# A decoder trunk on eight cores: where x lies, when the even layers' output projection runs, and where the sample blocks stand

**Profiler page.** The page is one execution under the profiler, slowest core; times in us unless marked ns, Lnnn a source line. Parts: engine busy times, 40 slices in busy tenths (PEclk is TensorE's granted clock), DMA queues, the critical chain, the costliest instruction groups (busy, mean ns, idle before and its releaser), DMA issues.

```text
span 2486.7 us, 63690 instructions; the slowest of 8 cores (2456.7 to 2486.7 us)
## 1 busy us (share of the span) xinstructions
PE 1942.9 (78%) x23499; PEld 1152.5 (46%) x23499; DVE 1348.4 (54%) x2669; ACT 1257.1 (51%) x2597; POOL 357.6 (14%) x466
## 2 busy tenths in 40 slices
PE   2687777877887869878778778787777776887797
PEld 1444544554545634434334454455455465343343
DVE  1366565546556327656456656555555552575565
ACT  2566565646566415552246656573656552465223
POOL 0022222222122100000001212222122110000000
PEclk9898999978998879999889988897888897998899
DMA  7110000200001154434451000020010023542506
GB/s 168 44 18 19 2 2 15 41 27 19 3 2 36 29 161 145 126 55 37 85 177 30 19 2 2 11 45 27 2 19 2 2 38 81 196 135 72 64 16 209
DMA packets 80257, 135.85 MB, mean 55 GB/s; under 512 B 23504, under 2 KB 35024, under 8 KB 76368
## 3 DMA queue, kind: packets, MB, share of 16 engines
q1 hardware_dynamic: 73904, 94.79, 12.3%
q0 software_dynamic: 6048, 36.98, 9.7%
HBM read 126.69 MB, written 42.04 MB: 68 GB/s over the span
## 4 chain that ended last, share of the span: by engine, by line
PE 51%; ACT 15%; DVE 14%; issue 10%; DMA 10%; DVEq 0%; ACTq 0%; SPq 0%; POOL 0%; POOLq 0%
PE p L1053 30%; ACT L1355 3%; DVE hT L1662 3%; ACT work L1381 3%; PE p L1075 3%; DMA spool_s<-spool 3%; DMA work<-xT 2%; PE p L1312 2%; PE p L1147 2%; DMA work<-xd 2%; PE py L1075 2%; PE p L1158 1%; ACT work L1475 1%; DMA opool<-work 1%; ACT work L1484 1%
## 5 line engine op out<-in xcount | busy, mean ns | idle before, releaser
L1053 PE MATMUL p<-hT,ws 128*128 128x512 bf16 (+2 forms) x4176 | 862.0, 364 | 127.9 <-ACT work L1425 16.5
L1053 PEld LDWEIGHTS p<-hT,ws 128*128 128x128 bf16 x4176 | 391.0, 104 | 511.7 <-issue 223.4
L1355 ACT ACT_TABLE_LOAD x195 | 250.2, 1283 | 4.7 <-PEq L2175 1.1
L1392 ACT ACTIVATE work<-work 128x512 bf16<-128x512 f32 (+1 forms) x200 | 107.1, 560 | 196.3 <-DVE work L1671 122.4
L1075 PE MATMUL p<-cb 128*128 128x128 bf16 x2063 | 159.8, 239 | 13.1 <-DMA cb<-consts 8.2
L1053 PE MATMUL p<-yTa,ws 128*128 128x512 bf16 (+1 forms) x640 | 148.2, 355 | 17.0 <-DVE work L1671 12.7
L1075 PEld LDWEIGHTS p<-cb 128*128 128x128 bf16 x2063 | 139.8, 108 | 32.2 <-issue 24.3
L1671 DVE TENSOR_TENSOR work<-work,p 128x512 f32<-128x512 f32 (+1 forms) x160 | 92.2, 602 | 110.4 <-PE p L1053 57.9
L1053 PE MATMUL p<-yTb,ws 128*128 128x512 bf16 (+1 forms) x640 | 147.0, 353 | 0.0
L1371 ACT ACTIVATE work<-p,prm 128x512 f32<-128x512 f32 (+1 forms) x130 | 81.6, 628 | 128.4 <-PE p L1053 108.3
L2050 POOL TENSOR_TENSOR Hp<-Hsum,eend 128x128 f32<-128x128 f32 x128 | 64.7, 505 | 547.0 <-DVE Hsum L1793 543.0
(11 more groups left out here) (188 smaller groups left out, 3669.6 us busy)
## 6 DMA issues: line engine op xcount, KB each, us to landing
xd<-work SPq DMA_DIRECT2D x96, 256.0 KB, 2.4
work<-xd SPq DMA_DIRECT2D x12, 2048.0 KB, 10.4
work<-xT SPq DMA_DIRECT2D x8, 2048.0 KB, 13.5
ws<-w_even POOLq DMA_DIRECT2D x14, 1024.0 KB, 8.6
ws<-w_odd POOLq DMA_DIRECT2D x14, 1024.0 KB, 10.8
yT<-work SPq DMA_DIRECT2D x32, 256.0 KB, 2.2
ws<-w_even POOLq DMA_DIRECT2D x8, 768.0 KB, 8.8
Hs<-swkv SPq DMA_DIRECT2D x8, 512.0 KB, 3.9
```

Source lines behind the costliest of these rows:

```text
L1053: ins = mm(M.ps[ps[0]][:, cols], lhsT=M.WS[slot[0]][:, w0 + k * 128:w0 + (k + 1) * 128], rhs=src(k, sl), start=k == 0, stop=k == 7)
L1355: e.add_instruction(mybir.InstLoadActFuncSet(name=M.nc.get_next_instruction_name(), engine=mybir.EngineType.Activation, act_func_set_id=fu ...
L1392: A(out=M.b[k % 2][:, 0:n], in_=M.xb[tb % 2][:, k, 0:n], func=AF.Square).then_inc(*B.on("act_norm", ("sq",) + s["b"]))
```

**Old kernel.**

| what | value |
|---|---|
| time, median of 3 runs | 2493.61 us |
| the profiled execution's own time | 2487.77 us |
| its span on the slowest core (core 7) | 2486.7 us |
| busy: TensorE, VectorE, ScalarE, GpSimd | 78%, 54%, 51%, 14% |
| chain that ended last: TensorE, ScalarE, VectorE, issue, DMA | 51%, 15%, 14%, 10%, 10% |
| mean granted clock of core 7 | 0.893 |
| the last sample scan's first step in layer 0 | 859.43 us |
| first addition to x in layer 0 | 918.28 us |

**Computes.**

```python
for layer in range(4):                     # even, odd, even, odd
    h = rmsnorm(x, norm_w[layer])
    if layer % 2 == 0:
        proj = h @ w_in                    # 1024 -> 4224
        # A: y_a = a_b * conv3(a_c * a_h) * silu(a_z)
        # B: RWKV-7 over 8 heads of 64, per token:
        #    sa = S @ (-kk);  S = S*w + sa (kk*a)^T + v k^T;  y = S @ r
        #    group norm, bonus (r*k*r_k).v, times silu(b_z)
    else:
        proj = h @ w_in                    # 1024 -> 2560
        # C: causal pooling; D: chunked spatial gating
    x = x + concat(branch1, branch2) @ w_out
y = rmsnorm(x, final_norm_w)
```

**Patch.** The x buffers now lie over other working buffers: the first over the operands PF, KF, VF, the matrices' buffers Nb, a set of rows and one of NTT, the second over the sets 0 and 1 of chunk matrices. The load of x gets a stream of its own that starts after the last matrices and the scan of item 8. The output projection waits block by block, and blocks 0 and 1 may run before the branches have ended; the norms of the odd layer still wait for all of them. In the second half of the heads the sample block comes first instead of last. Between two sample scans the plan leaves 10 us for the state.

```diff
+        rows(1)
+        chunk_set(2)
+        at[0] = WORK - 8192
         self.PF, self.KF, self.VF = ([part(512, BF16) for _ in range(2)] for _ in range(3))
...
         self.Nb = [[part(512, BF16).rearrange("p (u t) -> p u t", u=8) for _ in range(2)] for _ in range(2)]
+        rows(0)
+        self.NTT[0] = part(1024, BF16).rearrange("p (x u t) -> p x u t", x=2, u=8)
+        assert at[0] == WORK - 4096, at
+        chunk_set(0, False)
+        chunk_set(1)
...
+PASSED = 10.0
...
+def gen_evenx(P, L):
+    last = 18 * (L // 2) + 17
+    for tb, names in enumerate((("fk0", "fk1", "N0", "N1", "ps00", "ps01", "W0"), ("W0", "W1"))):
+        yield from until(P, lambda: P.did("batch", last) and P.did("chain", L, 8) and P.did("used", last - 2 + tb))
+        P.step("xload", L=L, tb=tb, free=[(n, P.turns[n]) for n in names])
+        P.past["xload", L, tb] = P.since + PASSED
 def gen_norms(P, L):
+    yield from until(P, lambda: L % 2 == 0 or P.past.get(("ends", L - 1), 0) == 4)
...
 def gen_out(P, L):
-    yield from until(P, lambda: P.past.get(("ends", L), 0) == 4 if L % 2 == 0 else P.past.get(("mixC", L), 0) == 2)
-    if L % 2 == 0:
-        P.step("evenout", L=L)
-        for tb in range(2):
-            P.step("xload", L=L, tb=tb)
+    yield from until(P, lambda: L % 2 == 0 or P.past.get(("mixC", L), 0) == 2)
     for tb in range(NTB):
+        if L % 2 == 0:
+            yield from until(P, lambda: P.did("epi", L, NTB + (tb + 1) % NTB) and all(P.did("mixA", L, g, tb) for g in range(4)),
+                             lambda: tb > 1 or ("xload", L, tb) in P.past, lambda: tb < 2 or P.past.get(("ends", L), 0) == 4)
+        if L % 2 == 0 and tb == 2:
+            P.step("evenout", L=L)
+            P.step("oddload", L=L + 1)
...
-                         lambda: x != "r" or P.did("lora", L, NTB - 1))
+                         lambda: x != "r" or P.did("lora", L, NTB - 1), lambda: x != "v" or P.did("wopen", L))
...
     for q in range(2):
...
+        yield from until(P, lambda: ("Hs",) not in P.past or P.did("Hs"))
         yield P.step("sx0", P.since, w=w, q=q, g0=g0, held=P.same.get("Hs"))
...
-        P.step("sx6", w=w, q=q)
+        st = P.step("sx6", P.since, w=w, q=q)
+        P.past["Hs",] = st["t"] + PASSED
...
     for pg in range(2):
-        for tb in range(NTB):
+        order = [*range(NTB)] if pg == 0 else [NTB - 1, *range(NTB - 1)]
+        for tb in order:
```

More of the change, by code:

```diff
@@ L238, in __init__, with chunk_set, rows @@
         self.eLx = part(520)
-        self.PF, self.KF, self.VF = ([part(512, BF16) for _ in range(2)] for _ in range(3))
[L240 to L245, removed]
-        self.Nb = [[part(512, BF16).rearrange("p (u t) -> p u t", u=8) for _ in range(2)] for _ in range(2)]
+        self.bonus = [part(1024).rearrange("p (q t) -> p q t", q=2) for _ in range(2)]
+        self.NR, self.KR, self.tok, self.NTT, self.QRF = [None] * 3, [None] * 3, [None] * 3, [None] * 3, [None] * 2
+        def chunk_set(i, ntt=True):
+            self.NR[i] = part(1024, BF16).rearrange("p (u a t) -> p u a t", u=8, a=2)
+            self.KR[i] = part(1024, BF16).rearrange("p (u a t) -> p u a t", u=8, a=2)
+            self.tok[i] = part(1536, BF16).rearrange("p (x u t) -> p x u t", x=3, u=8)
+            if ntt:
+                self.NTT[i] = part(1024, BF16).rearrange("p (x u t) -> p x u t", x=2, u=8)
+        def rows(i):
+            self.QRF[i] = [part(1024, BF16).rearrange("p (a t) -> p a t", a=2) for _ in range(2)]
+        rows(1)
+        chunk_set(2)
+        assert at[0] <= WORK - 8192, at
+        at[0] = WORK - 8192
+        self.PF, self.KF, self.VF = ([part(512, BF16) for _ in range(2)] for _ in range(3))
+        self.Nb = [[part(512, BF16).rearrange("p (u t) -> p u t", u=8) for _ in range(2)] for _ in range(2)]
+        rows(0)
[3 more added lines that the diff above has]
+        chunk_set(1)
         assert at[0] <= WORK, at
@@ L523, in gen_out @@
                 P.give(P.slot[L, run])
-            if tb == 0 and dblk == 0 and L % 2 == 0:
-                P.step("oddload", L=L + 1)
             P.same["adds", L].append(kw)
@@ L534, in gen_adds @@
         for dblk in range(8):
-            yield from until(P, lambda: P.did("out", L, tb, dblk))
+            yield from until(P, lambda: P.did("out", L, tb, dblk) and (L % 2 or tb > 1 or P.did("xload", L, tb)))
             st = P.step("oadd", P.since, tb == NTB - 1, **adds.pop(0))
@@ L666, in gen_joins @@
         yield P.step("jb", P.since, ps=t["bon"], b=b, **kw)
-        yield from until(P, lambda: P.did("p5", *d), lambda: n < 1 or P.did("matrices", L, n - 1, q),
+        yield from until(P, lambda: P.did("p5", *d) and P.did("wopen", L), lambda: n < 1 or P.did("matrices", L, n - 1, q),
                          lambda: n < 2 or P.did("chain", L, n - 2))
@@ L865, in gen_mixAs @@
             P.past["mixA", L] = P.past.get(("mixA", L), 0) + 1
+            P.past["mixA", L, g, tb] = P.since
             P.lock = None
@@ L891, in even_streams @@
     for pg in range(2):
-        for tb in range(NTB):
+        order = [*range(NTB)] if pg == 0 else [NTB - 1, *range(NTB - 1)]
+        for tb in order:
             smp = int(TBS[tb][2] > 1)
             it = dict(L=L, pg=pg, tb=tb, smp=smp, n=len(items), id=(L, len(items)), nh=1 if smp else 2, cw=2 if smp else 4,
-                      w={}, t={}, own={}, loads=[0, 0], made=[0, 0], opens=tb == 0, closes=tb == 3, lastitem=tb == NTB - 1, lastz=len(items) == 2 * NTB - 1)
+                      w={}, t={}, own={}, loads=[0, 0], made=[0, 0], opens=tb == 0, closes=tb == 3, lastitem=tb == order[-1], lastz=len(items) == 2 * NTB - 1)
             it["eends"] = ([("HS",) + it["id"] + (q,) for q in range(2)] if smp else
@@ L901, in even_streams @@
             Stream(4.3, gen_decays(P, L, items)), Stream(2.5, gen_part(P, L, items, "r", "j2")),
-            Stream(4.8, gen_part(P, L, items, "v", "j3")), Stream(lambda: 0.5 if P.claims else 0 if P.past.get(("mixA", L), 0) < 2 * P.past.get(("preps", L), 0) else 5, gen_mixAs(P, L)), Stream(4, gen_out(P, L)), Stream(2.7, gen_adds(P, L)), Stream(0, gen_norms(P, L + 1))]
+            Stream(4.8, gen_part(P, L, items, "v", "j3")), Stream(lambda: 0.5 if P.claims else 0 if P.past.get(("mixA", L), 0) < 2 * P.past.get(("preps", L), 0) else 5, gen_mixAs(P, L)), Stream(0, gen_evenx(P, L)), Stream(4, gen_out(P, L)), Stream(2.7, gen_adds(P, L)), Stream(0, gen_norms(P, L + 1))]
 def gen_odd(P, L):
@@ L1214, in pe_program @@
                                    over(s["over"]) if s["over"] else None,
+                                   ("mixB", it["L"]) if s["over"] and it["lastz"] and w["h"] == it["nh"] - 1 else None,
                                    *([over(x) for x in it["own"].values()] if s["lastc"] and w["h"] == it["nh"] - 1 else [])))
@@ L1268, in pe_program @@
                     ins = mm(M.ps[s["ps"][0]][hp, :], lhsT=tok[hp, 1, u, :], rhs=Vm[hp, :], start=False, stop=True)
-                ins.then_inc(*B.on("pe_c", ("ps",) + s["ps"], over(s["um"]), over(s["vm"]), over(s["over"]) if s["over"] else None,
-                                   ("mixB", it["L"]) if s["over"] and it["lastz"] else None))
+                ins.then_inc(*B.on("pe_c", ("ps",) + s["ps"], over(s["um"]), over(s["vm"]), over(s["over"]) if s["over"] else None))
         elif k_ == "e0":
@@ L2080, in sp_program @@
             elif L >= 0:
-                sp.wait_ge(*[("hT", L, t) for t in (3, 4)], *[("xs", L - 1, t) for t in (3, 4) if L])
-                if L % 2 == 0:
-                    sp.wait_ge(("mixB", L), *[("yT", L, 4, 1, pr) for pr in range(4)])
+                sp.wait_ge(*[("hT", L, t) for t in (3, 4)], *[("xs", L - 1, t) for t in (3, 4) if L], *[over(x) for x in s.get("free", [])])
             if L >= 1:
@@ L2134, in sp_program @@
             L = s["L"]
-            sp.wait_ge(("xn", L - 1, 0, 0))
+            sp.wait_ge(("mixB", L - 1), *[("yT", L - 1, 3, 1, pr) for pr in range(4)], *[("yT", L - 1, 4, 0, g) for g in range(4)])
             e.dma_start(out=M.lnrow, in_=M.lnrow_d[L // 2].partition_broadcast(128)).then_inc(*B.landed("in_lnrow", ("lnrow", L)))
```

**Estimate beforehand.** Even-layer ends were taken as bound by latency, not an engine. Up to about 70 us removed per end, less about 12, 20 and 5 to 10 us, nets about 33 us, 66 in all: 2427 us, 2385 to 2472 in 8 of 10 cases.

**Effect.** The kernel now needs 1.2% less time.

The changed kernel takes 0.9884 of the time before, 95% interval 0.9845 to 0.9923: some 29 us of the 2498.36 us measured beside it, where 66 us were forecast. The profiled execution took 2471.23 us, the longest of the four that the ratio rests on, 2463.27 to 2471.23 us.

A forecast was written before the change was run, and what follows sets the result against it.

The forecast's parts named there:

- 43 us of lone scan: End of each even layer: the last sample block, scanned with nothing beside it, leaves the path, about 43 us.
- its work and its poor filling inside: Inside the even layer: the scan's true work returns, about 12 us, plus 20 us poorly filled around two neighbouring sample blocks.
- The strongest way to the other side: Even layer: the 43 us move rather than vanish; only the loads' 26 us or less won, about 2470 us; no own chance.
- the wait of the sample scans for their state: Between sample scans: the plan leaves 10 us for the state's store and load, 2.64 and 3.79 us; no gain booked.
- 70 us for each end: Each of two even-layer ends: lone scan, exposed load and one output projection block removed, up to about 70 us.
- the exposed load: Even layer's end: the first load of x waits for the scan, then holds the chain 15.59 and 10.50 us; removed.
- one block, 14 us: Even layer's end: one block of output projection goes under the last prompt scan, taking about 14 us off the path.
- a badly covered end: After the last matrices: last prompt scan and epilogue, some 20 us, covered only in part; 5 to 10 us given back.

**Why the prediction was right in two parts and wrong in the third.**

**The cause.** The change has three parts that matter, told here by pairs of layers, an even one and the odd one after it. Two of them won about what was forecast; the third, the early output projection, was forecast to win and took part of it back. The kernel before with the sample blocks moved inwards alone, and the plan's 10 us for the state, takes 0.9920 of the time before, some 20 us less. With x over the early buffers and loaded early as well, but the output projection left at the end, it takes 0.9802, another 29 us less. With the output projection early, which is the whole change, it takes 0.9884: 0.8%, or some 20 us, given back. The two intervals (0.9788 to 0.9817, and 0.9845 to 0.9923) do not meet. The time is lost in the last prompt block of each even layer, the one that the output projection was to hide under: it takes 51.6 and 46.7 us with the early output projection beside it, and 39.0 and 33.5 us with the output projection after it.

**The moved scan: right in sum, by another way than forecast, and with luck.** The forecast let 43 us of lone scan leave the end of each even layer and gave 32 us back for its work and its poor filling inside: 11 us a layer. With the move alone the even layers changed by +3.9 and -18.3 us up to the end of their branches, and the time by some 20 us for both: nothing in the first pair, about 21 us in the second. That this is near 22 us in all is luck. The strongest way to the other side, that the scan moves rather than vanishes, was most of the truth: from one epilogue's last write to the next, the two neighbouring sample blocks take 128.5 and 125.0 us in the two even layers, where the two apart took 116.4 and 117.6 us. What became shorter are the four prompt blocks of the second half, which took 291.5 and 302.1 us, and 276.2 and 273.7 us with the move; why was not shown. On core 4 the wait of the sample scans for their state fell from 46.7 to 2.5 us in the two layers together, which the forecast named and gave no number. Within the whole change the worth of the order is not clear of the noise: with the sample blocks last again and the rest kept the kernel takes 0.9922 (0.9898 to 0.9947) of the time before, where the whole change takes 0.9884 (0.9845 to 0.9923).

**The load of x: right.** Of the forecast's 70 us for each end, some 13 us were for the exposed load. With the early load added, and the new places of the buffers that it needs, the time from the branches' end to the odd layer's first addition fell by 14.0 and 14.8 us; the even layers changed by -0.4 and +4.9 us, and the time fell by 29 us for two pairs, by the ratios.

**The output projection: the step that failed.** The forecast booked one block, 14 us, as taken from the path because it would go under the last prompt scan, and gave back 5 to 10 us for a badly covered end: a gain of 4 to 9 us a pair. It measured a loss. With the output projection early, the even layers are 12.6 and 18.6 us longer up to the end of their branches than with it late, and the stretch from there to the odd layer's first addition is no shorter: 294.4 and 276.3 us against 290.2 and 270.9 us. Two things were wrong. There was too little room for the work where it went: not one block but two, 128 multiplications, run beside the last prompt block (some 28 us of TensorE, an estimate from 100 multiplications that took 21.59 us), and TensorE is then busy for 45.11 of that block's 46.70 us, where it was busy for 31.20 of 36.50 us, much of it filler. And work was taken out of a stretch and called time, without asking what sets that stretch. On one core it took 275.30 us with 222.25 us of TensorE work when the output projection was early, and 270.20 us with 237.33 us when it was late. In the 21.7 us between the branches' end and the end of the odd layer's first norm block, TensorE has hardly anything else to do than the output projection; there it cost nothing, and inside the even layer it does.

**The odd layer, which the forecast left out.** With the early output projection, the time from the odd layer's last norm block to its first addition rose from 166.2 and 150.5 us to 185.9 and 169.9 us, and put back late it returned to 168.0 and 147.5 us. The trace showed three waits of TensorE there that were new or longer, up to 7.2 us, and it was tempting to call them the cause. With the norms held so that the order changed, that one was gone and the total stayed (296.4 and 275.0 us from the branches' end to the first addition). What this whole stretch does hang on are the transfers of the pooling states: with most of the samples' stores left out and the first load early, it fell to 258.1 and 258.6 us. It fell nearly as much with the output projection late (to 257 and 255 us), so these transfers do not explain the difference between the two. The granted clock differs too: from the last norm block of pair 2 to the first addition it was 0.89 on core 4 with the output projection early and 0.92 with it late, which is some 4 of the 22 us by the 130.45 us of TensorE work there (an estimate). What sets the remaining 255 to 259 us, which come out alike with two different amounts of TensorE work, stays open; so does whether some other order would let the early output projection win.

**The sum.** The forecast of 66 us is 22 us for the scan, 26 us for the loads and 18 us for the output projection (14 us less 5 us, twice). By the ratios these parts measured some 20, 29 and -20 us, together 29 us. How large the loss is stays less sure than its sign: by the stretches of the profiled executions, both pairs together, it is 41 us, and 31 us in the two kernels with light transfers. The range, 2385 to 2472 us, did not hold the median of 2486.47 us; the four executions that the ratio rests on, 2463.27 to 2471.23 us, lie at its upper edge, but against the kernel before they are 1.2% faster, where 2.7% were forecast.

**What to carry to other kernels.**

Before work is moved out of a stretch, ask what ends that stretch; if the engine idles there anyway, the work may cost nothing where it is. Then count the room where it is to go, without filler, against all of the work that will go there. Where one change has several parts, time it without each part in turn: here the change less one of its parts is the fastest kernel that computes everything (0.9802). A new wait in the trace is a place to look and no proof of a cause; a run in which that wait is gone tells. Parts that add up to the measured sum can do so by luck: see whether each is won where it was booked, in every layer.

**What was not expected of the hardware.**

A store in short rows was dear. The DMA view of the kernel after, core 4 (size of one, median us to landing), and of the kernel with light transfers:

```profile
xd<-work SPq DMA_DIRECT2D x96, 256.0 KB, 2.9
spool_s<-spool SPq DMA_DIRECT2D x8, 120.0 KB, 2.6
opool<-work SPq DMA_DIRECT2D x8, 120.0 KB, 15.4
```

```profile
opool<-work SPq DMA_DIRECT2D x16, 7.5 KB, 1.4
```

A store of 120 KB in rows of 60 bytes (15 values) lands after 15.4 us here (10.6 to 12.1 us in the other kernels that store it whole), one of 256 KB in rows of 2 KB after 2.9 us, and the load of 120 KB of pooling state in rows of 960 bytes after 2.6 us. Leaving out 15 of 16 sequences took 15,360 packets from the whole run (80,256 to 64,896) and 0.92 MB of 135.83 MB, and with the earlier load it took 16 to 36 us from the stretch up to each odd layer's first addition, in both kernels tried. The Trainium skill, "DMA: Bandwidth & Descriptors", section "Specifications", gives 512 bytes as the least transfer for full rate; the trace agrees as to the direction, with the landing times above. How much of the gain is the stores' and how much the earlier load's was not separated.
